# Quarter fold of a sequence transform made in the input projection, four column tiles projected ahead, table pieces loaded when a buffer is free

## What was changed

Four column tiles instead of two are projected while the tokens are normalized, in 24 pieces, up to two after a token tile. When a Fourier column tile has been evacuated, DVE folds its row twice (mirror about L/2, then about L/4) into four families of 516 or 517 tokens, and the row is stored folded. The second stage loads the rows as they are, all four at once, makes the channel transform in 20 units over four families in slots -1 to 8, and the sequence transform from slot 9 to 140 over 5 row tiles of 104 for even and for odd frequencies apart: 4 passes x 2 parts x 4 groups x 5 = 160 steps of three matmuls, 260 columns each as before. Even and odd frequencies are interleaved by strided writes. A table piece holds 520 frequencies of up to two row tiles, of which a pass reads every second one; three stage buffers instead of four; a load is issued right behind the `table_low` that frees its buffer.

```diff
+AHEAD_COLS = 4
 def projections_ahead():
-    n = 0
+    pieces, n = AHEAD_COLS * CHUNKS, 0
     for t in range(N_TILES):
-        ahead = [n] if n < 2 * CHUNKS and last_tile_of(n // 2) < t else []
+        ready = AHEAD_COLS * len([c for c in range(CHUNKS) if last_tile_of(c) < t])
+        coming = AHEAD_COLS * len([c for c in range(CHUNKS) if last_tile_of(c) < t + 1])
+        upto = min(n + 2, ready, max(n, coming - AHEAD_COLS - 1)) if coming > ready else min(n + (2 if ready - n > 3 else 1), ready - 1)
+        ahead = range(n, max(n, upto))
         n += len(ahead)
         yield t, ahead
-    yield None, range(n, 2 * CHUNKS)
+    yield None, range(n, pieces)
...
+                pool.wait_ge(normed, N_TILES)
+                pool.wait_ge(transposed, N_TILES)
                 for row, v in enumerate((dram["ln0_g"], dram["ln0_b"])):
...
+                def fold_features(j):
+                    n = j - F_TILE
+                    row, c, s = u_rows[j % 2], cos_half, sin_half[:]
+                    dve.wait_ge(evacuated, CHUNKS * (j + 1))
...
+                    dve.tensor_tensor(c[:, 1:], ahead, mirror, ALU.add).then_inc(halves_made, 1)
+                    dve.tensor_tensor(c[:, :1], row[:, :1], row[:, :1], ALU.add).then_inc(halves_made, 1)
+                    dve.tensor_tensor(s[:, 1:], ahead, mirror, ALU.subtract).then_inc(halves_made, 1)
+                    dve.wait_ge(halves_made, 3 * n + 3)
+                    for family, (x, first, op) in enumerate(((c, 0, ALU.add), (c, 0, ALU.subtract),
+                                                             (s, 1, ALU.subtract), (s, 1, ALU.add))):
+                        at = FAMILY_START[family] + first
+                        dve.tensor_tensor(row[:, at:at + QUARTER - first], x[:, first:QUARTER],
+                                          x[:, QUARTER + 1:HALF + 1 - first][:, ::-1], op).then_inc(folded, 1)
...
-FOLD_TILES, FOLD_ROWS = 9, 115
-N_FREQ_CHUNKS, FREQ_CHUNK = 4, 260
+FOLD_TILES, FOLD_ROWS = 10, 104
+QUARTER_TILES = FOLD_TILES // 2
+N_FREQ_CHUNKS, FREQ_CHUNK = 2, 520
+PASSES, PASS_COLS = 2 * N_FREQ_CHUNKS, FREQ_CHUNK // 2
...
-SEQ_STEPS = SEQ_UNITS * FOLD_TILES
-LAST_FOLD_SLOT = FOLD_UNITS // 2
-FIRST_SEQ_SLOT = LAST_FOLD_SLOT + 5
+SEQ_STEPS = SEQ_UNITS * QUARTER_TILES
+FIRST_FOLD_SLOT = -1
+LAST_FOLD_SLOT = FIRST_FOLD_SLOT + FOLD_UNITS // 2 - 1
+FIRST_SEQ_SLOT = LAST_FOLD_SLOT + 1
-STAGED = 4
-SPLIT_LAG = 3
+STAGED = 3
...
                     for i, slot in enumerate(piece_slots):
-                        if slot - SPLIT_LAG + 1 == n:
+                        if i < STAGED and n == FIRST_LOAD_SLOT + i // 2:
                             load_piece(i)
                         if slot + 1 == n:
                             table_low(i)
+                            if i + STAGED < PIECES:
+                                load_piece(i + STAGED)
...
                         for j in range(J):
                             if g == 0 and j % PIECE_TILES == 0:
                                 pe.wait_ge(table_lo_made, TABLE_PIECES * (2 * chunk + part) + j // PIECE_TILES + 1)
-                            last = three_pass(pe, sums[:, u % 2, :K], fold_hi[:, j, part, cols], fold_lo[:, j, part, cols],
-                                              table_hi[:, part, j, :], table_lo[:, part, j, :], j == 0, j == J - 1)
+                            r = fold_rows(j)
+                            last = three_pass(pe, sums[:, u % 2, :K], fold_hi[:r, j, family, cols], fold_lo[:r, j, family, cols],
+                                              table_hi[:r, part, j, :], table_lo[:r, part, j, :], j == 0, j == J - 1)
...
-                def add_features(g):
...
-                    dve.tensor_tensor(u_fold[:, s, 0, 1:], ahead, mirror, ALU.add).then_inc(u_added, 1)
...
-                    dve.tensor_tensor(z_low[:, g % 2], cos_sum[:, g], sums[:, u % 2, :K], ALU.subtract).then_inc(z_made, 1)
-                    dve.tensor_tensor(z_high[:, g % 2][:, ::-1], cos_sum[:, g], sums[:, u % 2, :K],
-                                      ALU.add).then_inc(z_made, 1)
+                    high = z_high[:, g][:, ::-1][:, chunk % 2::2]
+                    dve.tensor_tensor(z_low[:, g, chunk % 2::2], high, sums[:, u % 2, :K], ALU.subtract).then_inc(z_made, 1)
+                    dve.tensor_tensor(high, high, sums[:, u % 2, :K], ALU.add).then_inc(z_made, 1)
```

More of the change, by code:

```diff
@@ L190, in store_u, with store_piece @@
                 def store_u(j, slot):
-                    ahead = isinstance(j, int) and j < 2
-                    sp.wait_ge(evacuated, 2 * CHUNKS if ahead else CHUNKS * j + CHUNKS)
-                    sp.dma_start(u_t[ds(P * j, P), :], u_out[:, slot, :]).then_inc(u_stored[slot], 16)
+                    if isinstance(j, int) and j in FOURIER_TILES:
+                        sp.wait_ge(folded, 6 * (j - F_TILE + 1))
+                    else:
+                        sp.wait_ge(evacuated, CHUNKS * j + CHUNKS)
+                    sp.dma_start(u_t[ds(P * j, P), :], u_rows[slot]).then_inc(u_stored[slot], 16)
+                def store_piece(n):
+                    c, j = divmod(n, AHEAD_COLS)
+                    sp.wait_ge(evacuated, n + 1)
+                    sp.dma_start(u_t[P * j:P * (j + 1), CHUNK * c:CHUNK * (c + 1)], piece_place(n)
+                                 ).then_inc(piece_stored[n % CHUNKS], 16)
                 load_x(0, 0, free=False)
@@ L200, in _ @@
                 load_w(1, 1, free=False)
[L201 to L204, removed]
-                for s in range(2):
-                    load_w(s + 2, s)
-                    store_u(s, s)
-                with sp.Fori(1, IN_TILES // 2 - 1) as i:
+                waiting = []
+                for t, ahead in projections_ahead():
+                    if t is not None and t + 2 < N_TILES:
+                        load_x(t + 2, t % 2)
+                    if t in (0, 1):
+                        load_w(t + 2, t)
+                    for n in waiting:
+                        store_piece(n)
+                    waiting = ahead
+                for s in range(2):
+                    load_w(AHEAD_COLS + s, s)
+                for n in waiting:
+                    store_piece(n)
+                for j in range(AHEAD_COLS, FOURIER_TILES.stop):
+                    load_w(j + 2, j % 2)
+                    store_u(j, j % 2)
+                with sp.Fori(FOURIER_TILES.stop // 2, IN_TILES // 2 - 1) as i:
                     for s in range(2):
@@ L214, in _ @@
                 for s in range(2):
-                    sp.wait_ge(u_stored[s], 16 * (IN_TILES // 2))
+                    sp.wait_ge(u_stored[s], 16 * (IN_TILES - AHEAD_COLS) // 2)
+                for c in range(CHUNKS):
+                    sp.wait_ge(piece_stored[c], 16 * AHEAD_COLS)
             @block.gpsimd
@@ L281, in split_hi, with weight_hi @@
                     act.activation(h_hi[:, :, ds(start_of(t), n)], h_full[:, slot, :, :n], ACT.Copy).then_inc(hi_made, 1)
-                def weight_hi(j, slot, round_, free=True):
+                def weight_hi(j, slot, round_):
                     act.wait_ge(w_loaded[slot], 16 * (round_ + 1))
-                    if isinstance(j, int) and j == 2:
-                        act.wait_ge(proj_done, 2 * CHUNKS - 1)
-                    elif free:
+                    at = slot
+                    if isinstance(j, int) and j < AHEAD_COLS:
+                        at = j
+                    elif isinstance(j, int) and j < AHEAD_COLS + 2:
+                        act.wait_ge(proj_done, AHEAD_COLS * (CHUNKS - 1) + slot + 1)
+                    else:
@@ L299, in evacuate @@
                 def evacuate(j, slot, round_):
-                    act.wait_ge(u_stored[slot], 16 * round_)
+                    if not isinstance(j, int) or j >= AHEAD_COLS + 2:
+                        act.wait_ge(u_stored[slot], 16 * (round_ - AHEAD_COLS // 2))
                     for c in range(CHUNKS):
-                        evacuate_chunk(CHUNKS * j + c, (CHUNKS * slot + c) % 4, slot, c)
+                        act.wait_ge(proj_done, CHUNKS * j + c + 1)
+                        if isinstance(j, int) and j == AHEAD_COLS:
+                            act.wait_ge(piece_stored[c], 16 * AHEAD_COLS)
+                        act.activation(u_rows[slot][:, c * CHUNK:(c + 1) * CHUNK], proj[:, (CHUNKS * slot + c) % 4, :CHUNK],
+                                       ACT.Copy).then_inc(evacuated, 1)
@@ L305, in _ @@
+                for j in range(2):
+                    weight_hi(j, j, 0)
                 act.wait_ge(gains_loaded, 16)
@@ L360, in weight_lo @@
                 def weight_lo(j, slot):
+                    at = j if isinstance(j, int) and j < AHEAD_COLS else slot
                     dve.wait_ge(w_hi_made, j + 1)
-                    dve.tensor_tensor(w_lo[:, slot], w_stage[:, slot], w_hi[:, slot].bitcast(F32),
+                    dve.tensor_tensor(w_lo[:, at], w_stage[:, slot], w_hi[:, at].bitcast(F32),
```

(103 more changed lines are left out.)

199 lines of the change are left out of this document (91 added, 108 removed).

## What the kernel has to compute

```python
# L = 2064 tokens (16 meta + 2048), D_MODEL = 1024, 8 heads of 64, 4 Fourier groups of 128 channels
def hybrid_mixer(h, w_in, b_gate, sink, w_attn_o, w_four_o, w_out):
    u = jnp.einsum('bld,dn->bln', h, w_in)            # 3328 columns: q, k, v, 512 Fourier, 2048 gates
    attn = windowed_gqa_alibi_sink(q, k, v, sink)     # 128-query blocks, 384 keys, 8 heads
    four = fourier_mix(uf)
    gates = jax.nn.sigmoid(ug + b_gate)
    merged = gates0 * (attn @ w_attn_o) + gates1 * (four @ w_four_o)
    return merged @ w_out

def fourier_mix(u):
    uf = u.reshape(B, L, 4, 128)
    z = jnp.fft.fft2(uf, axes=(1, 3), norm='ortho').real      # over positions and over group channels
    return z.reshape(B, L, 512)

def reference(...):
    h = layer_norm(concat(meta, x), ln0_g, ln0_b)
    h = layer_norm(ALPHA * h + hybrid_mixer(h, ...), ln1_g, ln1_b)
    h = layer_norm(ALPHA * h + expert_choice_moe(h, ...), ln2_g, ln2_b)   # 16 experts, top-258 tokens each
    return h[:, 16:]
```

## Where the time went without the edit

| | us |
|---|---|
| median of 3 runs (lowest, highest) | 3476.73 (3470.24, 3482.84) |
| profiled execution: its own time, span | 3473.56, 3471.9 |
| busy PE / DVE / ACT / POOL in the span | 3143.8 / 1696.8 / 1369.4 / 758.6 |
| first store of `u_t` / last one is issued | 115.1 / 661.5 |
| first load of the attention stage / last store of `four_t` is issued | 666.4 / 1014.4 |
| mean granted TensorE clock (1 is full) | 0.947 |

### One profiled run, no edit

One profiled execution on the slowest core, in us unless ns is written; L12 is line 12 of the kernel. 1 busy time (PEld: TensorE's weight loads), 2 busy tenths in 40 slices (PEclk: granted clock), 3 DMA queues, 4 the chain that ended last, 5 costly groups with the idle time before them and its releaser, 6 DMA issues. The chain is left out here.

```text
span 3471.9 us, 61036 instructions
## 1 busy us (share of the span) xinstructions
PE 3143.8 (91%) x24484; PEld 3072.0 (88%) x24484; DVE 1696.8 (49%) x3124; ACT 1369.4 (39%) x2323; POOL 758.6 (22%) x524
## 2 busy tenths in 40 slices
PE   6999999788977999956999999999999999999970
PEld 5899999778866888846999999999999999999970
DVE  6100000167855565555555555565555555555537
ACT  6211111167753433402444444444444444444422
POOL 1566200144421232221011110111011110111116
PEclk9999999888988999967999999999999999999995
DMA  3333322355644433324666666666566666666635
GB/s 116 130 132 124 95 73 73 107 115 125 143 125 147 127 112 114 119 76 121 193 188 181 198 193 194 192 180 199 189 198 188 191 191 202 190 178 201 192 91 208
DMA packets 494182, 530.18 MB, mean 153 GB/s; under 512 B 77136, under 2 KB 458976, under 8 KB 490000
## 3 DMA queue, kind: packets, MB, share of 16 engines
q1 hardware_dynamic: 410336, 432.49, 40.6%
q0 software_dynamic: 81328, 86.25, 9.7%
q10 hardware_dynamic: 2304, 8.39, 0.6%
HBM read 440.06 MB, written 86.66 MB: 152 GB/s over the span
## 5 line engine op out<-in xcount | busy, mean ns | idle before, releaser
L2080 DVE TENSOR_TENSOR moe_w_lo<-moe_stage,moe_w_hi 128x2048 fp32r<-128x2048 f32 (+1 forms) x320 | 651.2, 2075 | 332.5 <-ACT moe_w_hi L2023 331.7
L1931 PE MATMUL moe_sums<-moe_x_lo,moe_w_hi 128*128 128x258 f32 x3072 | 756.6, 284 | 0.9 <-DVE moe_x_lo L2096 0.9
L1932 PE MATMUL moe_sums<-moe_x_hi,moe_w_hi 128*128 128x258 f32 x3072 | 752.7, 282 | 0.0
L1931 PEld LDWEIGHTS moe_sums<-moe_x_lo,moe_w_hi 128*128 128x128 f32 x3072 | 583.8, 190 | 1.2 <-DVE moe_x_lo L2096 1.2
L1932 PEld LDWEIGHTS moe_sums<-moe_x_hi,moe_w_hi 128*128 128x128 f32 x3072 | 582.5, 190 | 0.0
L2023 ACT ACTIVATE moe_w_hi<-moe_stage 128x2048 fp32r<-128x2048 f32 (+1 forms) x320 | 539.2, 1731 | 22.5 <-DMA moe_stage<-in_w_e_down 14.0
L1936 PE MATMUL moe_sums<-moe_x_hi,moe_w_lo 128*128 128x258 f32 x3072 | 432.6, 283 | 0.0
L100 PE MATMUL inp_proj<-inp_h_hi,inp_w_lo 128*128 128x344 f32 x1248 | 403.0, 323 | 14.7 <-DVE inp_h_lo L357 11.9
L101 PE MATMUL inp_proj<-inp_h_lo,inp_w_hi 128*128 128x344 f32 x1248 | 402.4, 322 | 0.0
L102 PE MATMUL inp_proj<-inp_h_hi,inp_w_hi 128*128 128x344 f32 x1248 | 401.2, 322 | 0.0
L1936 PEld LDWEIGHTS moe_sums<-moe_x_hi,moe_w_lo 128*128 128x128 f32 x3072 | 395.2, 190 | 0.0
(11 more groups left out here) (220 smaller groups left out, 5788.5 us busy)
## 6 DMA issues: line engine op xcount, KB each, us to landing
moe_stage<-in_w_e_gate SPq DMA_DIRECT2D x96, 1024.0 KB, 5.1
moe_stage<-in_w_e_up SPq DMA_DIRECT2D x96, 1024.0 KB, 7.1
moe_stage<-in_w_e_down SPq DMA_DIRECT2D x128, 768.0 KB, 9.2
u_t<-inp_u_out SPq DMA_DIRECT2D x26, 1032.0 KB, 5.0
mrg_gate<-u_t SPq DMA_DIRECT2D x56, 256.0 KB, 3.2
inp_w_stage<-in_w_in SPq DMA_DIRECT2D x26, 512.0 KB, 6.1
mid_early_fold<-in_seq_dft POOLq DMA_DIRECT2D x24, 350.4 KB, 5.8
inp_x_in<-in_x SPq DMA_DIRECT2D x16, 512.0 KB, 3.4
```

The costliest lines, as they stand in the source:

```text
L1931: pe.matmul(out, w, x_lo[:, k, :], start=first and n == 0, stop=False)
L1932: pe.matmul(out, w, x_hi[:, k, :], start=False, stop=False)
L2080: dve.tensor_tensor(w_lo[:, s, :w], stage[:, s, :w], w_hi[:, s, :w].bitcast(F32), ALU.subtract).then_inc(w_lo_made, 1)
```

## A guess before measuring

The prediction took PE as the nearly full engine in both changed stretches. From 3476.7 us it took 17 us for the input projection and 36 us (28 plus about 8) for the attention and Fourier stage: 3424 us, range 3402 to 3448.

## Measured

The edit saved 2.4% of the run time.

| | kernel before | changed kernel |
|---|---|---|
| median (lowest to highest), us | 3473.48 (3468.98 to 3482.84) | 3391.49 (3390.39 to 3392.33) |
| profiled span, us | 3471.9 | 3390.6 |
| last projection matmul of the first stage starts, us | 660.6 | 640.0 |
| first matmul of the merge stage starts, us | 1031.3 | 954.0 |
| from there to the end, us | 2440.6 | 2436.6 |

The ratio is 0.9763, 95% interval 0.9747 to 0.9779: 82 us less. The first stage gave 20.6 us, the attention and Fourier stage 56.7 us (370.7 to 314.0). The stages behind them have unchanged code; they took 2437 to 2444 us in all profiled executions of this study, so the 4.0 us by which they differ here lie within their spread. Of the 56.7 us, 47.0 lie in the last 120 slots (272.1 to 225.1 us), 3.6 ahead of them and 6.1 behind the last head.

A forecast was written before the change was run, and what follows sets the result against it.

The forecast's parts named there:

- the one from the matmuls to the slot: Attention and Fourier stage: less PE work shortens a slot from 2.22 to 2.0 us, 28 us saved in 126 slots.
- the fullest engine beside PE: Attention and Fourier slots: DVE, busy 1.85 us a slot, becomes the fullest engine as PE falls to about 1.65 us.
- PE's 48 to 52 us of matmuls: Attention and Fourier stage: 384 matmuls fewer, at 0.124 to 0.136 us each; not all of it shows.
- The start of the stage: Start of the attention and Fourier stage: no folding ahead and sequence steps from slot 9 give about 8 us more.
- The input projection: First stage: twelve further pieces fill PE's waits for normalized tokens, about 20 us fillable, 17 us counted as saved.
- The folds on DVE: Input projection: the four folds fall where DVE is idle and cost nothing.
- The way to the other side: Second stage at clock 0.7 instead of 0.95: PE work grows some 90 us, time about 3510 us; chance of slower 0.03.

## Afterwards

### Why the prediction was wrong

The prediction said 3424 us (3402 to 3448), 53 us faster; measured were 3391.5 us, 82 us faster. The direction was right, the size too small, and the time lies below the range.

**The main cause of the outcome** is in the attention and Fourier stage, which became 56.7 us shorter; the input projection gave 20.6 us. The largest single cause in that stage that an experiment isolates is when the pieces of the Fourier table are loaded. Asked for as soon as a buffer is free, in the kernel before and with nothing else changed, they take 20.7 us off; put back to three slots ahead in the changed kernel they cost 22.3 us. Leaving 384 sequence matmuls out of the kernel before takes 16.7 us off, adding 384 to the changed kernel costs 9.3 us. Both done to the kernel before give 30.1 us (31.9 in this stage of its trace); both undone in the changed kernel, this stage is still 35.0 us shorter than in the kernel before. So 24.8 to 35.0 us of the 56.7 are isolated by no run; what the rows say of them stands below.

**The step that failed** is the one from the matmuls to the slot: "I expect 2.0 us a slot, 0.22 saved in 126 slots, 28 us". It took the slot of 2.22 us (one head of attention with its share of the Fourier transform) as PE's work with a little waiting, and it had no term for the table loads at all, although they are a named part of the change. In the trace of the kernel before ACT waited 24.8 us for table pieces in 279 us; ACT works in order, so exponentials and splits stood still behind them, PE waited 13.1 us for exponentials, up to 4.2 us at a time, and behind the longest of these waits the granted clock was 0.50 for some microseconds. With the loads alone made early, those 13.1 us were gone and PE's busy time for the same heads was about 9 us less, at a mean clock of 0.96 instead of 0.93. The stretch from 850 to 900 us showed PE 91% busy at a clock of 0.93, which read like a full engine. With the 384 matmuls added to the changed kernel PE made all the old matmuls at 98% busy in 1.95 us a slot: more than a tenth of the old slot of 2.27 us (over the 120 slots from slot 15 on) was not PE's work at full clock. The measured slot is 1.88 us, so those 120 slots gave 47.0 us where 28 were expected of 126. DVE was expected to be the fullest engine beside PE; it is ACT, by a little (87% of the stretch of sequence steps, DVE 84%).

**PE's 48 to 52 us of matmuls**, the work of the 384 that the quarter fold takes away, were counted rightly; that not all of it would show was right too, but 28 us was too much. Alone it is 9 to 17 us. When the 384 were left out of the kernel before, the slots ended at other waits, PE being idle for 16% of the stretch. So the total of the slots came out too small although the term for the matmuls was too large: one error hid part of the other.

**The start of the stage** was to give about 8 us, because no folding stands ahead of it and the sequence steps begin at slot 9. Up to slot 15 it is 3.6 us shorter (67.9 to 64.3 us from the end of the first stage). The part on the sequence steps is refuted: with the matmuls and the late loads back, starting them at slot 15 instead of 9 changed nothing (3413.94 against 3415.93 us, with overlapping ranges). From the first scores to slot 15 the traces show 43.9 us instead of 52.2, 8.3 less, but the first scores come 20.4 us after the end of the first stage instead of 15.7. PE's wait for the first loaded tile there is 16.4 us instead of 13.7, and two units of the channel transform, 3.6 us of PE, now stand ahead of the first head. That the 8.3 us come from the missing fold is not shown by a run.

**What else the second stage gained.** Between the kernel before with both the early loads and only 160 steps of three matmuls (338.8 us in this stage) and the changed kernel (314.0 us) lie 24.8 us: 16.3 in the 120 slots from slot 15, 4.9 behind the last head, 3.6 at the start. No run isolates them. In the 120 slots DVE is busy 13.4 us less, ACT 6.3 us less and GpSimd (POOL) 34 us less. Groups of DVE by form (count, then busy us, mean ns of one, idle before), first of the kernel before with early loads and 160 steps, then of the changed kernel:

```profile
L952 DVE TENSOR_TENSOR mid_q_split<-mid_q_raw,mid_q_split 64x1024 fp32r<-64x1024 f32 x14 | 21.2, 1516 | 0.4
L979 DVE TENSOR_TENSOR mid_sink_in<-mid_sink,mid_neg_max 128x8 f32<-128x8 f32 x15 | 12.2, 814 | 0.0
```

```profile
L1044 DVE TENSOR_TENSOR mid_q_split<-mid_q_raw,mid_q_split 64x1024 fp32r<-64x1024 f32 x14 | 18.2, 1303 | 0.4
L1071 DVE TENSOR_TENSOR mid_sink_in<-mid_sink,mid_neg_max 128x8 f32<-128x8 f32 x15 | 3.3, 220 | 0.0
```

The first form splits the queries, the second is a sum of 8 columns for the softmax. In the first of these two kernels seven of the 15 small sums overlap a table split on GpSimd and take 0.27 to 2.58 us; the other eight overlap none and take 0.15 to 0.17 us. So the long ones waited inside the instruction. In the changed kernel two of the 15 overlap another GpSimd sum and take 0.61 and 0.69 us, and the other 13, which overlap none, 0.15 to 0.16 us. GpSimd's table splits are fewer and shorter there (in the stretch of sequence steps 24 of 780 columns were 44.6 us in the kernel before, now 14 of 520 and 8 of 260 are 24.7 us). How often the two meet depends on the order in time as well: in the kernel before itself the small sums took 196 ns on average, and it was the query splits that were long (1762 ns).

The Trainium skill, SBUF — State Buffer, "Who interferes with whom", says that a VectorE instruction with two SBUF inputs contends with a GpSimd instruction that reads SBUF. The trace agrees: both forms above have two such inputs, the long small sums are those beside a GpSimd instruction, and the `mid_p_lo` subtraction, one of whose inputs is in PSUM, took 548 ns in both kernels. ACT's part is its table splits: 22 of 780 columns were 18.6 us, now 12 of 520 are 8.0 us and the rest are short ones of 260. So the quarter fold halves more than the matmuls: it also nearly halves the table columns that ACT and GpSimd split (18,720 to 10,400), which the prediction did not count. The 24 loads stay, since a pass uses every second frequency of what it loads. That these make the 16.3 us is read from the rows and not shown by a run.

**The input projection** was to give 17 us, from filling PE's waits under the normalization with the twelve further pieces. The size was near (20.6 us), the mechanism right only in part. PE's waits in the first 160 us fell by 16.3 us, and PE's busy time for the same matmuls of this stage by 4.7 us (617.9 to 613.2), for which there was no term; from 60 to 90 us the granted clock was 1.00 instead of 0.89. But it is not the number of pieces that counts. With at most one piece after each token tile, 13 ahead of the end of the normalization instead of 19, the time stayed (3390.7 us). With the old counts, 10 ahead, it rose by 8.7 us, of which the trace shows 3.3 in this stage. The larger part, 17.3 us in the trace, comes with four column tiles even at the old counts: PE waited 2.2 us instead of 11.9 for split tokens. The other order on DVE and ACT acts in that run too and was not taken apart from it. The folds on DVE cost nothing visible, as predicted: PE is busy in all 480 us from 160 to 640 us.

**The way to the other side, less clock for a PE with gaps**, did not come. In the stretch of sequence steps PE was busy 89% of the time at a mean granted clock of 0.96, before 92% at 0.93. The gaps are of another kind: in that stretch the longest wait of PE is 1.6 us now and was 4.2 us before. That this difference keeps the clock up fits the stretches around the long stall, but no run varies it alone.

### What to carry to other kernels

In a pipeline with fixed orders, look first for waits on transfers in the engines that are not full: one late load stops everything behind it on its engine, and here moving the loads was worth at least as much as 384 matmuls (20.7 us against 16.7 in the kernel before, where the intervals overlap, and 22.3 against 9.3 in the changed kernel). An engine that is 91% busy at a reduced clock is not shown to be the bound: set its busy time at full clock against the slot before pricing work taken from it. From 850 to 900 us PE made 334 matmuls; at the 0.124 us each of the stretch at clock 1.00 that is, as an estimate, 41 of the 50 us. Price each named part of a change by its own row, and expect parts to overlap: the early loads and the left-out matmuls, 20.7 and 16.7 us alone, were 30.1 together. Ask also what a change of the algorithm takes off the engines beside the one that it was made for.

### What the runs showed of the hardware

A stall of PE of 4.2 us was followed by a stretch of 6 us at a granted clock of 0.50, in which a matmul took 0.21 us of busy time instead of 0.12; in the next stretch the clock was 0.94. Of three table loads issued by GpSimd within 4 us, the last was used 7.4 us after its issue, with a DMA share of 1.04 in the 6 us before its use; over all 24 loads the median time to landing is 5.8 us, and 4.6 us in the same kernel with the loads issued early. VectorE sums of 128x8 with both inputs in SBUF took 0.15 to 0.17 us beside no GpSimd instruction and up to 2.58 us beside a GpSimd table split, while subtractions of 128x384 with an input in PSUM stayed at 548 ns on average.
